# The end of a two-layer-trunk step: transposes of unscaled tiles first, the root on tokens, the scale put on as tiles leave PSUM

**Trace summary.** The page is one execution under the profiler, slowest core; times in us unless marked ns, Lnnn a source line. Parts: engine busy times, 40 slices in busy tenths (PEclk is TensorE's granted clock), DMA queues, the critical chain, the costliest instruction groups (busy, mean ns, idle before and its releaser), DMA issues.

```text
span 3164.7 us, 56709 instructions
## 1 busy us (share of the span) xinstructions
PE 3051.0 (96%) x22395; PEld 2943.2 (93%) x22395; DVE 1927.0 (61%) x2280; ACT 1084.2 (34%) x1482; POOL 417.2 (13%) x681
## 2 busy tenths in 40 slices
PE   7999999999999999999999999999989989899896
PEld 6999998888888889999999999999989989899896
DVE  5222423545555555443378888788877787777885
ACT  3111323333333333221233333333353343433443
POOL 2720113111111100000000000000010110100100
PEclk7999999999999999999999999999999999999998
DMA  6254554333333333444434444444464454645535
GB/s 181 78 144 115 146 151 109 88 100 93 96 97 90 100 96 111 124 125 138 128 99 133 129 150 139 138 145 132 149 220 146 154 211 158 230 134 183 202 130 167
DMA packets 401498, 431.92 MB, mean 136 GB/s; under 512 B 19501, under 2 KB 359021, under 8 KB 398094
## 3 DMA queue, kind: packets, MB, share of 16 engines
q1 hardware_dynamic: 357798, 266.42, 29.5%
q0 software_dynamic: 43568, 163.65, 15.4%
HBM read 345.24 MB, written 92.73 MB: 138 GB/s over the span
## 4 chain that ended last, share of the span: by engine, by line
PE 86%; DVE 5%; DMA 4%; issue 2%; ACT 1%; SPq 0%; POOL 0%; DVEq 0%; POOLq 0%; ACTq 0%
PE PS L2274 38%; PE PS L1896 36%; PE PS L2109 3%; DMA b<-in_w_down_dram 2%; PE PS L2102 2%; PE PS L2221 1%; DVE ring_lo L1522 1%; PE PS L2088 1%; DMA hid_r<-ffn_scratch 1%; PE PS L1930 1%; DMA xn<-in_x_sample_dram 1%; PE PS L2090 1%; PE PS L1976 1%; PE PS L2073 1%; PE PS L2135 1%
## 5 line engine op out<-in xcount | busy, mean ns | idle before, releaser
L1896 PE MATMUL PS<-movA_hi,w_hi 128*128 128x288 f32 x2464 | 546.6, 304 | 7.2 <-DVE w_lo L1245 2.1
L1896 PE MATMUL PS<-movA_lo,w_hi 128*128 128x288 f32 x2464 | 530.0, 297 | 0.0
L1896 PE MATMUL PS<-movA_hi,w_lo 128*128 128x288 f32 x2464 | 529.8, 297 | 0.0
L2274 PE MATMUL PS<-hid_r,ring_hi 128*128 128x288 f32 x1984 | 501.1, 300 | 15.1 <-DVE ring_lo L1522 15.1
L2274 PE MATMUL PS<-a_hi,ring_hi 128*128 128x288 f32 x1488 | 442.4, 297 | 19.1 <-DVE a_lo L1768 7.3
L2274 PE MATMUL PS<-s_hi,ring_hi 128*128 128x288 f32 x1488 | 439.8, 296 | 7.9 <-DVE ring_lo L1522 7.0
L2274 PE MATMUL PS<-a_lo,ring_hi 128*128 128x288 f32 x1488 | 440.8, 296 | 0.0
L2274 PE MATMUL PS<-a_hi,ring_lo 128*128 128x288 f32 x1488 | 439.3, 295 | 0.0
L2274 PE MATMUL PS<-s_hi,ring_lo 128*128 128x288 f32 x1488 | 437.9, 294 | 0.0
L1896 PEld LDWEIGHTS PS<-movA_hi,w_hi 128*128 128x128 f32 x2464 | 398.6, 191 | 27.0 <-issue 21.3
L1896 PEld LDWEIGHTS PS<-movA_hi,w_lo 128*128 128x128 f32 x2464 | 400.1, 190 | 0.0
(11 more groups left out here) (338 smaller groups left out, 4875.1 us busy)
## 6 DMA issues: line engine op xcount, KB each, us to landing
b<-in_w_up_dram SPq DMA_DIRECT2D x64, 1024.0 KB, 5.7
b<-in_w_down_dram SPq DMA_DIRECT2D x64, 1024.0 KB, 6.6
raw<-in_w_in_dram SPq DMA_DIRECT2D x64, 512.0 KB, 5.0
raw<-in_w_in_dram SPq DMA_DIRECT2D x29, 1024.0 KB, 5.8
ffn_scratch<-ffn_out POOLq DMA_DIRECT2D x32, 576.0 KB, 3.6
x_tile<-x_scratch POOLq DMA_DIRECT2D x32, 576.0 KB, 7.0
x_scratch<-ffn_out POOLq DMA_DIRECT2D x62, 288.0 KB, 5.5
raw<-in_w_o_dram SPq DMA_DIRECT2D x16, 1024.0 KB, 6.1
```

What stands on the lines that cost most here:

```text
L1896: ins = pe.matmul(dst[:, h, :], w, x[:, k, HALF * h:HALF * h + HALF], start=first and j == 0 and a == 0, stop=last and j == len(ks) - 1 an ...
L2274: ins = pe.matmul(dst, w, x[:, k, :], start=j < 4 and k == 0 and a == 0, stop=k == 7 and a == 2, skip_group_check=j >= 4)
```

**Old kernel.**

| what | value |
|---|---|
| median of three runs | 3172.4 us |
| profiled execution, its own time | 3166.57 us |
| its span in the trace | 3164.7 us |
| TensorE busy, VectorE busy, ScalarE busy | 3051.0, 1927.0, 1084.2 us |
| last matmul of the last down unit starts | 3123.24 us |
| first transpose of the last step starts | 3140.04 us |
| last store is put on SyncE's queue | 3162.03 us, for 0.49 us |
| GpSimd's queue issues the two loads of `x2T` | 3109.43 and 3117.47 us |
| memory traffic, four slices of 1.75 us from 3112.5 us | 353, 358, 408 and 334 GB/s |

**Task.**

```python
def rmsnorm(x, g):
    xf = x.astype(F32)
    y = xf * lax.rsqrt(jnp.mean(xf * xf, axis=-1, keepdims=True) + EPS)
    return (y * g.astype(F32)).astype(x.dtype)
...
    return x + jnp.square(jax.nn.relu(h @ w_up)) @ w_down
...
    y_prompt = rmsnorm(xp, g_final)
    y_sample = rmsnorm(xs, g_final)
```

**Change tried.** The loads back go into two tiles, `xo[0]` (residual tiles 0 to 7) and `xo[1]` (8 to 13, while 14 and 15 are made in place). ScalarE multiplies each tile by its gain in place (`out_scale`), eight of them ahead of its copy of the last unit's first quarter (`c11_out`). For the last unit VectorE adds the old residual to parts that are ready earlier and adds the PSUM bank last; squares are taken by quarter or half tile. TensorE turns groups of four feature tiles for 128 tokens into one bank of 512 features (`turn_out`), 20 such groups over seven banks, two of them ahead of the sum of squares. That sum is now ten fp32 matmuls with one column each, so that each token has its own partition; the root works on 128x5. ScalarE (even groups) and VectorE (odd ones) multiply by the root as they copy out of PSUM into `yN`, and each group is one store in rows of 512 columns (2 KB each). The loops of this step are unrolled.

```diff
--- before.py
+++ after.py
@@ -105,7 +105,7 @@
         A_lo = at("movA_lo", [P, KT, TOK], RX + 36864, F32R)
         B_hi = at("movB_hi", [P, KT, TOK], RM, F32R)
         B_lo = at("movB_lo", [P, KT, TOK], RM + 36864, F32R)
-        x2T = at("x2T", [P, KT, TOK], RX)
+        xo = [at(f"x_out{j}", [P, 8, TOK], o) for j, o in enumerate((RX, RM))]
         H = at("hid_in", [P, KT, TOK], RX + 36864)
         H_r = at("hid_r", [P, KT, TOK], RX + 36864, F32R)
         A11_hi, A11_lo, A12_hi, A12_lo = (at(n, [P, 8, HALF], RX + 9216 * j, F32R) for j, n in
@@ -231,10 +231,7 @@
         t1, U2, t5, U3 = (at(n, [P, HALF], RT + 1152 * j) for j, n in enumerate(("t1", "u2", "t5", "u3")))
         Fs = [at(f"ffn_sum{b}", [P, 3, HALF], RN + 3456 * b) for b in range(2)]
         xt = at("x2_tile", [P, 2, TOK], RN)
-        yT = [at(f"yT{s}", [P, TOK], RX + 36864 + 2304 * s) for s in range(4)]
-        yn = [at(f"yn{s}", [P, TT, P], RX + 46080 + 2560 * s) for s in range(4)]
-        rF = at("rF", [P, TOK], RX + 56320)
-        tF = at("tF", [P, TOK], RX + 58624)
+        yN = at("y_rows", [P, TT, D], RX + 18432)
 
         PS = ctx.enter_context(nc.psum_tensor("PS", [P, 8, 512], F32))
 
@@ -283,6 +280,12 @@
                     src = rows[:, :, 32 * h + d0:32 * h + d0 + NCR[j]].rearrange("p r d -> p d r")
                     ins = copy(crT[j][64 * h:64 * h + 64, :, g:g + 2 * n - 1:2], src)
             return ins
+
+        def y_tile(n):
+
+            c, t = divmod(n, TT)
+            rows = P if t < 4 else NS
+            return c, t, rows, (0, 1, 2, 3, 5, 6, 7)[n % 7]
 
         def halves(t2d):
             return t2d.rearrange("p (h n) -> p h n", h=2)
@@ -309,9 +312,9 @@
             block_made block_high block_ready
             b1_full b2_full diff_made op_high op_ready prod_done
             t1_copied t5_copied u2_made u3_made c11_done c_made f_made f_stored0 f_stored1
-            f_squared f_summed xt_loaded x2_back
+            f_squared f_summed xt_loaded x2_back0 x2_back1
             blk_loaded0 blk_loaded1 blk_loaded2 blk_loaded3 blk_loaded4 blk_loaded5 blk_loaded6
-            yT_scaled y_turned yn_done yn_stored0 yn_stored1 yn_stored2 yn_stored3""".split()
+            x_part x_scaled_out y_turned yn_act yn_dve y_stored""".split()
         S = {n: sem(n) for n in names}
         raw_full = [S["raw_full0"], S["raw_full1"]]
 
@@ -492,19 +495,13 @@
                 for u in range(PARTS):
                     unit_weights(down_load, 4 * PLAIN + PRODUCTS * (PARTS * g + SUMS + u), u)
 
-            def y_quad(i):
-                for s in range(4):
-                    sp.wait_ge(S["yn_done"], 8 * i + 2 * s + 2)
-                    col = bass.ds(P * (4 * i + s), P)
-                    sp.dma_start(y_p[0].rearrange("(t p) n -> p t n", p=P)[:, :, col], yn[s][:, 0:4, :])\
-                        .then_inc(S[f"yn_stored{s}"], 16)
-                    sp.dma_start(y_s.rearrange("b t n -> (b t) n")[:, col], yn[s][0:NS, 4, :])\
-                        .then_inc(S[f"yn_stored{s}"], 16)
-
-            with sp.Fori(0, 4) as i:
-                y_quad(i)
-            for s in range(4):
-                sp.wait_ge(S[f"yn_stored{s}"], 32 * 4)
+            for n in range(4 * TT):
+                c, t, rows, _ = y_tile(n)
+                col = slice(512 * c, 512 * c + 512)
+                sp.wait_ge(S["yn_dve" if n % 2 else "yn_act"], n // 2 + 1)
+                out = y_p[0, P * t:P * t + P, col] if t < 4 else y_s.rearrange("b t n -> (b t) n")[:, col]
+                sp.dma_start(out, yN[0:rows, t, col]).then_inc(S["y_stored"], 16)
+            sp.wait_ge(S["y_stored"], 16 * 4 * TT)
             sp.wait_ge(S["out_stored"], 16)
             sp.wait_ge(S["copied_out"], 16 * (3 + 4 * NB))
 
@@ -829,11 +826,11 @@
                     xt_next(g + 1, 0)
 
             last = 8 * PLAIN + PRODUCTS * (SUMS + PARTS * GROUPS - 1)
-            for a, b, j in ((0, 8, 1), (8, 14, 5)):
+            for q, (b, j) in enumerate(((8, 1), (6, 2))):
                 pool.wait_ge(S["prod_done"], last + j)
                 for h in range(2):
-                    pool.wait_ge(S[f"f_stored{h}"], 32 * (4 * GROUPS + 12 + (2 if b == 8 else 4 - h)))
-                pool.dma_start(x2T[:, a:b, :], x2_d[a:b].rearrange("k p t -> p k t")).then_inc(S["x2_back"], 16)
+                    pool.wait_ge(S[f"f_stored{h}"], 32 * (4 * GROUPS + 12 + (4 - h if q else 2)))
+                pool.dma_start(xo[q][:, 0:b, :], x2_d[8 * q:8 * q + b].rearrange("k p t -> p k t")).then_inc(S[f"x2_back{q}"], 16)
 
 
         @block.scalar
@@ -1207,28 +1204,40 @@
                 if d:
                     final_square(d - 1)
             end = SUMS + PARTS * GROUPS
+
+            def out_scale(m):
+                x = xo[m // 8][:, m % 8, :]
+                act.activation(x, x, ACT.Copy, scale=gfin[:, m:m + 1]).then_inc(S["x_scaled_out"], 1)
+
+            act.wait_ge(S["x2_back0"], 16)
+            for m in range(8):
+                out_scale(m)
             act.wait_ge(S["prod_done"], 8 * PLAIN + PRODUCTS * end - 2)
             act.wait_ge(S["f_stored1"], 16 * (UNITS + 8 * GROUPS - 2))
             act.wait_ge(S["sq_used"], KT + 1 + 2 * 6)
             c11_out(end - 1, 1)
-            act.wait_ge(S["f_made"], UNITS + 8 * GROUPS)
-            act.activation(Ft[1][:], x2T[:, 14:16, :], ACT.Square).then_inc(S["sq_ready"], 1)
+            act.wait_ge(S["x2_back1"], 16)
+            for m in range(8, 12):
+                out_scale(m)
+            act.wait_ge(S["x_part"], 2)
+            act.activation(Ft[1][:, 0, 0:HALF], xo[1][:, 6, 0:HALF], ACT.Square).then_inc(S["sq_ready"], 1)
+            act.wait_ge(S["x_part"], 3)
+            act.activation(Ft[1][:, 1, :], xo[1][:, 7, :], ACT.Square).then_inc(S["sq_ready"], 1)
+            act.wait_ge(S["x_part"], 4)
+            act.activation(Ft[1][:, 0, HALF:], xo[1][:, 6, HALF:], ACT.Square).then_inc(S["sq_ready"], 1)
             act.wait_ge(S["root_in"], 3)
-            act.activation(rF[:], tF[:], ACT.Sqrt).then_inc(S["root_done"], 1)
-
-
-            def y_quad(i, first=False):
-                for s in range(4):
-                    act.wait_ge(S["y_turned"], 4 * i + s + 1)
-                    if not first:
-                        act.wait_ge(S[f"yn_stored{s}"], 32 * i)
-                    act.activation(yn[s][:, 0:4, :].rearrange("p t n -> p (t n)"), flat(s)[:, 0:SEQ], ACT.Copy)\
-                        .then_inc(S["yn_done"], 1)
-                    act.activation(yn[s][0:NS, 4, :], flat(s)[0:NS, SEQ:], ACT.Copy).then_inc(S["yn_done"], 1)
-
-            y_quad(0, first=True)
-            with act.Fori(1, 4) as i:
-                y_quad(i)
+            act.activation(st5[2][:, 0:TT], st5[1][:, 0:TT], ACT.Sqrt).then_inc(S["root_done"], 1)
+            for m in (12, 13):
+                out_scale(m)
+            act.wait_ge(S["sq_ready"], KT + PARTS + 2)
+            for m in (15, 14):
+                out_scale(m)
+            act.wait_ge(S["root_made"], 3)
+            for n in range(0, 4 * TT, 2):
+                c, t, rows, b = y_tile(n)
+                act.wait_ge(S["y_turned"], n + 1)
+                act.activation(yN[0:rows, t, 512 * c:512 * c + 512], PS[0:rows, b, :], ACT.Copy,
+                               scale=st5[2][0:rows, t:t + 1]).then_inc(S["yn_act"], 1)
 
 
         @block.vector
@@ -1855,28 +1864,42 @@
             sum3(u, 1)
             dve.wait_ge(S["f_stored1"], 16 * (UNITS + 8 * GROUPS - 2))
             c22_out(u, 1)
+            dve.wait_ge(S["xt_loaded"], 16 * PARTS * GROUPS)
+            dve.wait_ge(S["u2_made"], u + 1)
+            f = Ft[1]
+            dve.tensor_tensor(f[:, 0, HALF:], U2[:], xt[:, 0, HALF:], ALU.add).then_inc(S["f_summed"], 1)
+            dve.tensor_tensor(f[:, 1, 0:HALF], U2[:], xt[:, 1, 0:HALF], ALU.add).then_inc(S["f_summed"], 1)
+            dve.wait_ge(S["c_made"], 3 * u + 1)
+            dve.tensor_tensor(xo[1][:, 7, HALF:], f[:, 1, HALF:], xt[:, 1, HALF:], ALU.add).then_inc(S["x_part"], 1)
             final_add(PARTS - 2)
-            c12_out(u, 1)
-            c21_out(u, 1)
-            x2_add(GROUPS - 1, PARTS - 1, x2T[:, 14:16, :])
-            final_add(PARTS - 1)
+            dve.wait_ge(S["c11_done"], u + 1)
+            dve.tensor_tensor(xo[1][:, 6, 0:HALF], f[:, 0, 0:HALF], xt[:, 0, 0:HALF], ALU.add).then_inc(S["x_part"], 1)
+            dve.wait_ge(S["prod_done"], 8 * PLAIN + PRODUCTS * u + 6)
+            dve.wait_ge(S["f_summed"], 3 * UNITS + 2)
+            dve.tensor_tensor(xo[1][:, 7, 0:HALF], bank(1, 2), f[:, 1, 0:HALF], ALU.add).then_inc(S["x_part"], 1)
+            dve.wait_ge(S["sq_ready"], KT + PARTS + 1)
+            dve.wait_ge(S["sq_used"], KT + 1 + 2 * (PARTS - 1))
+            dve.tensor_tensor(sqsum[:], sqsum[:], f[:, 1, :], ALU.add).then_inc(S["sq_used"], 1)
+            dve.wait_ge(S["prod_done"], 8 * PLAIN + PRODUCTS * u + 7)
+            dve.tensor_tensor(xo[1][:, 6, HALF:], bank(1, 3), f[:, 0, HALF:], ALU.add).then_inc(S["x_part"], 1)
+
```

(83 more changed lines are left out.)

**Effect.** Change in run time: -0.28%.

The median goes from 3171.31 us (12 runs) to 3162.64 us (12 runs), 8.7 us or 0.28% less; the ratio is 0.9972, with a 95% interval of 0.9964 to 0.998. Single runs of one kernel lie 9 to 14 us apart (3159.75 to 3174.24 before, 3157.67 to 3167.03 after), and the two profiled executions show why their spans can't be compared: after spans 3165.4 us, 0.7 more than before, but its last matmul of the down projection ends at 3133.2 us, and that of before at 3123.5. Nothing ahead of the last unit was changed. So the traces are compared by the tail, from the end of that matmul to the end of the span: 41.2 us before, 32.2 us after, 9.0 us less, close to the 8.7 us of the medians. One trace of each kernel is behind such a number.

What follows compares the result with a forecast made beforehand. In the tail only latency and stores count: sums end near 3135.5, root at 3138, stores start near 3139 and land about 3152.5, 12 us below 3164.7. Forecast 3160.0 us, range 3156.0 to 3166.5.

Steps and rivals of the forecast that it cites:

- The direction and what carries it: Tail after the last product: the end comes 12 us below 3164.7, with a chance of 0.87 for faster.
- The root: Tail, after the column sums: on 128x5 every step takes about 0.2 us, so it falls from some 8 us to 2.
- The price in front of it: ScalarE before the column sums: eight scalings ahead of the copy, four before the squares; TensorE's sums start some 3 us later.
- The column sums: TensorE before the root: ten matmuls in two passes each, 0.1 to 0.2 us a pass, ending near 3135.5 us.
- The stores: End of the tail: 20 instead of 32, 4.7 MB, 12 to 13 us from near 3139; the last lands about 3152.5.
- The length of the rows: Output stores: 512-byte rows ran at 238 GB/s before; longer rows, whose loads reached 334 to 408, were taken at 360.
- The rival that was named: Tail: first load lands at 3126, stores stay at 238 GB/s, 20 us; about 3174 us measured; no separate chance given.

**Why the prediction was right, and where a term was off.**

**The direction and what carries it: right.** The change was forecast to take 12.4 us off (3160.0 us, range 3156.0 to 3166.5); it took 8.7 us (3162.64). The main cause is that the tail behind the last matmul of the down projection, in which TensorE's big products no longer hide anything, fell from 41.2 to 32.2 us: 6.1 us of that lie between the first store's issue and the end (22.4 to 16.3 us), where 20 stores in long rows took the place of 32, and 2.9 ahead of it. Three parts make up the gain. With the change's 20 stores in rows of 512 columns put into the old kernel alone, the median is 3168.46 us, 3.0 below before. With the wide root's VectorE work (reciprocal, products on 128x576) added to the changed kernel it is 3165.66 us: narrowing VectorE's part of the root to 128x5 is worth 3.0 us by the medians and 4.6 by the traces. What lies between those two kernels, 2.8 us by the medians, is left for transposing before the root is known and letting two engines put the scale on as they copy, less the price of the scalings below; that part was not run by itself. Each of the three numbers is uncertain by some 3 to 4 us (the first is 0.3 to 7.3 us by its interval), so the split by medians is only rough.

**The root: right.** It was taken to fall from some 8 us to 2; it went from 8.2 to 1.7.

**The price in front of it: right, and large.** The prediction said that eight scalings ahead of ScalarE's copy of the last quarter, and four ahead of the squares, would let the column sums begin some 3 us later than before, at about 8.4 us after the last product. They began at 7.9, where before it was 5.1: ScalarE's copy of the last quarter started 2.2 us after the last product, and its last square ended 7.8 us after it. With only ScalarE's order changed, so that squares go first, the sums began at 1.1 us, the tail was 25.4 us and the median 3157.17 us, 5.5 below the change. Of the 6.5 us by which the root became shorter, 2.8 went into the later start of the sums and 1.8 into sums that took longer: most of what it brought was spent again, and the order of the work on ScalarE decides both: with the squares first the sums began 4.0 us sooner than in the old kernel and took as long as there, 2.3 us.

**The column sums: nearly right.** Ten matmuls with one column each were put at 2 to 4 us from transposes at either clock, and some 3.5 of it was used in the sum; the trace has 4.1 us at a granted clock of 0.50. In the kernel with the squares first they took 2.3 us at 1.00. The prediction had both levels but didn't say that the wait it had itself forecast would put the sums on the lower one. The Trainium skill, "TensorE: Matmul & The Clock Gate", section "What's actually happening", says that the gate sets the clock by how busy the array has been of late, to one of two levels; the two stretches of the sums agree: 0.50 where TensorE had been idle for 2.7 us, had done eight transposes and had been idle for 3.6 us more, 1.00 where the idle time before the sums was 0.24 us. Behind the sums the second kernel's clock was 0.64 over 3.6 us in which TensorE was busy throughout, for which no run shows the reason.

**The stores: the step that failed.** "At 360 GB/s or 0.6 us an issue, 12 to 13 us; the last lands about 3152.5", 13.5 us from the first store to the end. It is 16.3 us, and this 2.8 us is most of the 3.3 us by which the tail was longer than forecast (28.9 against 32.2; the first store came 0.5 late). The rate was nearly right: over 13.0 us the DMA engines were busy all the time and moved 351 GB/s. What the sum put at next to nothing is what stands around the bytes: 0.9 us from the first issue to the first bytes, and 2.4 us from the end of the full stretch to the end of the span. Of this 0.6 us belongs to the one execution that was profiled, in which the last store landed late; in three other kernels with the same 20 stores the stretch was 15.7 us. The queue was not the limit: with only half of each row stored, in the same 20 stores, the issues took 10.26 us (0.51 each) with the DMA engines 72% busy, and the landing 1.9 more, 12.1 us in all; with all bytes single issues grew to 1.21 us and the 20 took 12.84. So "360 GB/s or 0.6 us an issue" were rightly taken as alternatives, of which the longer counts, but the landing comes on top of either, and the start on top of the bytes. The Trainium skill, "DMA: Bandwidth & Descriptors", section "Anatomy of one DMA — SWDGE (gpsimd) path", puts a fixed cost of about 2.0 us on a transfer of GpSimd's queue, with the bytes on top. These stores are on SyncE's queue, where the half-size ones (128 KB) landed 2.0 us after their issue and the old kernel's of 256 KB 2.3, so most of that time didn't grow with the bytes, which agrees with a floor of that order; with the DMA engines full the changed kernel's took 3.1.

**The length of the rows: given too much.** The lower rate, 238 GB/s, was put down to rows of 512 bytes. With the same 20 stores broken into 512-byte packets the DMA engines moved 278 GB/s where they were full, the stretch was 18.9 us instead of 16.3, and the median, 3162.89 us, didn't move beyond the scatter. So 238 GB/s was not what 512-byte rows allow, though they do cost something: 278 against 351 GB/s, or 2.6 us of the 6.1 by which the store stretch became shorter. In the old kernel the DMA engines were only 83% busy at 238 GB/s. Its trace points to a queue that issued 32 stores, a pair every 1.3 us, and to ScalarE, which waited for stores to land before it could fill their buffers again; neither was run by itself.

**The rival that was named (loads that crowd each other and land late, stores at 238 GB/s) didn't come:** with both loads issued two microseconds apart the first still landed after 11.0 us, 3.1 us ahead of the last product, as had been worked out from the 11.2 us of the old kernel's load, and the stores moved 351 GB/s.

**What to carry to other kernels.**

At the end of a program nothing hides latency, so write down, for each engine there, what its next instruction waits for and who waits for its result: independent work (here scalings) must stand behind the instruction that the chain needs, not in front of it, even if its data come first. Narrowing a long root from 576 elements a partition to 5 pays most of its length only when the work put in its place is not ahead of it. For a run of stores, work out the queue's time for all issues and the time of the bytes at the rate of full DMA engines, take the longer one, and add the landing of the last store (here some 2 us) and, where the bytes are the longer, the time until the first ones move (0.9 us).

**What the runs showed of the hardware that had not been expected.**

- An issue on SyncE's queue is not of fixed cost: a store from 128 partitions took 0.36 us as the first of the 20 and up to 1.21 us with the DMA engines full; with half the bytes, and the engines 72% busy, the longest took 0.59 us. Twenty issues one behind another took 10.26 us there.
- Packets of 512 bytes to memory cost less than the rate of before suggested: with the DMA engines full they moved 278 GB/s in 512-byte packets and 351 GB/s in 2 KB packets. The Trainium skill, "DMA: Bandwidth & Descriptors", section "Specifications", has 512 bytes as the least transfer for line rate; here that length still was 2.6 us slower in the trace.
- An fp32 matmul with a single column shows as two weight loads and two matmuls, and one follows the other after 0.43 us at the lower clock and 0.22 at the upper one, no less than two transposes of 128 columns there (18 in 3.40 us and 33 in 3.60).
- TensorE's clock in the tail is kept or lost by the order of another engine: of the 6.8 us that moving ScalarE's squares took off the tail, 1.8 are faster sums on TensorE. It was not kept for long: 1.00 over the sums, 0.64 over the 3.6 us of transposes behind them.
